# Value pages issued from GpSimd's queue, between its gathers, instead of from SyncE's queue

## The diff under test

Loading a group of pages becomes a helper that takes the queue. SyncE keeps the keys and the small loads. GpSimd issues a value group before every fourth gather, the last group of the sequence before behind the gathers, then the first three of the sequence itself; the last sequence's remaining groups come at the end.

```diff
+            def load_pages(queue, which, b, g):
+
+                n = b * GROUPS + g
+                ring, buf, arrive, free = ((KG, kpage, k_in, k_free), (VG, vpage, v_in, v_free))[which]
+                after(queue, free, n - ring + 1)
+                at = b * PAGES + g * KR
+                _, pages = nc.values_load_multi_w_load_instructions(k.table[0:1, at:at + KR], engines=[queue.engine], min_val=0, max_val=POOL - 1)
+                for i, pg in enumerate(pages):
+                    slot = (n % ring) * KR + i
+                    queue.dma_start(buf[:, slot, :].unsqueeze(1),
+                                    k.cache_fox[bass.ds(pg, 1), :, which, :].rearrange("a p n -> p a n")).then_inc(arrive[n % ring], 16)
+
...
                 for g in range(KG):
-                    load_pages(0, 0, g)
+                    load_pages(sp, 0, 0, g)
                 load_small(0)
                 for b in range(NB):
                     for g in range(GROUPS):
-                        if b and g + VG < GROUPS:
-                            load_pages(1, b - 1, g + VG)
                         if b and g == 3:
                             load_small(b)
                         if g + KG < GROUPS:
-                            load_pages(0, b, g + KG)
+                            load_pages(sp, 0, b, g + KG)
                         elif b < LASTB:
-                            load_pages(0, b + 1, g + KG - GROUPS)
-                        if g + VG >= GROUPS:
-                            load_pages(1, b, g + VG - GROUPS)
+                            load_pages(sp, 0, b + 1, g + KG - GROUPS)
 
                 sp.wait_ge(k_free, NB * GROUPS)
                 sp.dma_start(wout[:, :, :], k.w_out.rearrange("(c p) n -> p c n", p=P)).then_inc(wout_in, 16)
-                for g in range(VG, GROUPS):
-                    load_pages(1, LASTB, g)
...
                 for b in range(NB):
                     after(pool, small_free, b)
                     for n in range(NSLC):
+                        if n % 4 == 0 and b:
+                            load_pages(pool, 1, b - 1, VG + n // 4)
                         at = b * NSLC + n
                         nc.gpsimd.indirect_dma_start(
...
+                    if b:
+                        load_pages(pool, 1, b - 1, GROUPS - 1)
+                    for g in range(VG):
+                        load_pages(pool, 1, b, g)
+                for g in range(VG, GROUPS):
+                    load_pages(pool, 1, LASTB, g)
```

## What the kernel has to compute

```python
def _fox_sample(q, kv, logf, pool_kv, pool_logf, page_table, l):
    k_past = pool_kv[l, page_table, :, 0].reshape(DB, past, FOX_H, HD)
    v_past = pool_kv[l, page_table, :, 1].reshape(DB, past, FOX_H, HD)
    ...
    s_p = jnp.einsum('bqhd,bshd->bhqs', q, k_past).astype(jnp.float32) * scale + a_new[..., :, None] + r_past[..., None, :]
    ...
    p = _masked_softmax(jnp.concatenate([s_p, s_n], axis=-1), m[None, None]).astype(q.dtype)
    o = (jnp.einsum('bhqs,bshd->bqhd', p[..., :past], v_past)
         + jnp.einsum('bhqs,bshd->bqhd', p[..., past:], kv[:, :, 1]))

# selected blocks, in _nsa_sample
kv_sel = pool_slc[l, phys[..., None], rows, :, gi]
```

## The kernel as it stood

| what | value |
|---|---|
| median of 3 runs | 1762.8 us (1754.1 to 1763.29) |
| the profiled execution's own time, its span | 1757.07 us, 1755.3 us |
| granted TensorE clock, mean | 0.862 |
| PE (matmul) busy | 1423.3 us (81%) |
| DVE busy | 701.3 us (40%) |
| POOL busy | 174.8 us (10%) |
| queue q1 (SyncE) | 220.43 MB, 37.7% of 16 engines' span |
| queue q0 (GpSimd) | 17.83 MB, 3.2% |
| waits for value pages at L1594, PE and PEld | 92.9 us and 112.9 us (they overlap) |
| waits for key pages at L1872, DVE | 224.7 us |

### Its profile

How to read it: one execution, slowest core, us unless ns; L and a number is a source line. 1 busy time by engine, 2 the same in 40 slices (tenths; PEclk the granted TensorE clock), 3 DMA queues, 4 the chain that set the end, 5 groups by cost and what they waited for, 6 DMA issues and landing times.

```text
span 1755.3 us, 25192 instructions
## 1 busy us (share of the span) xinstructions
PE 1423.3 (81%) x8870; PEld 1010.8 (58%) x8870; DVE 701.3 (40%) x1100; ACT 257.5 (15%) x681; POOL 174.8 (10%) x157
## 2 busy tenths in 40 slices
PE   2589639999978889888889686969688786968996
PEld 2589528878767755555576452636354444534482
DVE  1343021100024334566575373736355556543202
ACT  0101140110010013444111110101010101000102
POOL 0000001000022000000402212030403040200000
PEclk9799869999995558899999897979889898989868
DMA  8884133121222140000693867769695949485710
GB/s 224 252 267 133 61 118 99 43 80 49 72 70 43 37 169 37 1 1 1 215 313 105 299 225 254 264 226 310 195 326 155 351 128 329 156 296 201 231 60 25
DMA packets 231403, 281.82 MB, mean 161 GB/s; under 512 B 37597, under 2 KB 154870, under 8 KB 230830
## 3 DMA queue, kind: packets, MB, share of 16 engines
q1 hardware_dynamic: 156270, 220.43, 37.7%
q10 hardware_dynamic: 68576, 41.96, 8.5%
q0 software_dynamic: 6432, 17.83, 3.2%
HBM read 273.22 MB, written 11.11 MB: 162 GB/s over the span
## 4 chain that ended last, share of the span: by engine, by line
PE 19%; SPq 14%; issue 10%; DVE 4%; DMA 3%; ACT 0%; ACTq 0%; DVEq 0%
SPq L1484 8%; PE bank L1562 6%; SPq L1481 5%; DMA d_kpage<-in_cache_fox_kv 2%; PE score_banks L1693 2%; PE bank L1681 2%; PE bank L1570 2%; PE score_banks L1652 1%; PE score_banks L1681 1%; PE bank L1594 1%; DVE d_sf L1877 1%; DVE d_kpage L1872 1%; PE score_banks L1580 1%; DMA d_win<-in_x_sample 1%; PE score_banks L1654 1%
## 5 line engine op out<-in xcount | busy, mean ns | idle before, releaser
L1562 PE MATMUL bank<-xnT,e_wg 128*128 128x260 f32 x1152 | 291.4, 412 | 1.4 <-issue 0.8
L1562 PEld LDWEIGHTS bank<-xnT,e_wg 128*128 128x128 f32 x1152 | 233.7, 207 | 80.8 <-issue 40.0
L1872 DVE TENSOR_TENSOR d_kpage<-d_kpage,d_qrow 128x2048 f32<-128x2048 f32 x64 | 145.9, 2289 | 228.8 <-DMA d_kpage<-in_cache_fox_kv 224.7
L570 PE MATMUL score_banks<-xnT,oT 128*128 128x260 f32 (+2 forms) x896 | 201.9, 385 | 9.0 <-DMA oT<-in_w_in 9.0
L1546 POOL DMA_INDIRECT d_slc<-in_cache_nsa_slc,selrow x128 | 141.3, 1104 | 550.6 <-PE score_banks L1654 510.1
L570 PEld LDWEIGHTS score_banks<-xnT,oT 128*128 128x128 f32 (+2 forms) x896 | 164.7, 185 | 41.5 <-DMA oT<-in_w_in 9.3
L1594 PE MATMUL bank<-d_vpage,d_pf 128*8 128x512 f32 x512 | 92.8, 746 | 100.9 <-DMA d_vpage<-in_cache_fox_kv 92.9
L227 PE MATMUL score_banks<-c_cols,c_w 64*64 64x128 f32 (+2 forms) x2560 | 122.6, 258 | 62.2 <-DMA c_w<-in_w_cmp 32.4
L227 PEld LDWEIGHTS score_banks<-c_cols,c_w 64*64 64x64 f32 x2560 | 121.4, 142 | 63.2 <-issue 63.2
L1877 DVE TENSOR_REDUCE d_sf<-d_kpage 128x32 f32<-128x2048 f32 x64 | 145.4, 2279 | 0.0
L1570 PE MATMUL bank<-oT,e_wb 128*128 128x512 f32 x192 | 97.8, 656 | 0.0
(11 more groups left out here) (350 smaller groups left out, 1565.6 us busy)
## 6 DMA issues: line engine op xcount, KB each, us to landing
d_kpage<-in_cache_fox_kv SPq DMA_DIRECT2D x256, 256.0 KB
d_vpage<-in_cache_fox_kv SPq DMA_DIRECT2D x256, 256.0 KB
e_wg<-in_w_in ACTq DMA_DIRECT2D x36, 512.0 KB
c_page<-in_cache_nsa_cmp SPq DMA_DIRECT2D x128, 128.0 KB
oT<-in_w_in SPq DMA_DIRECT2D x13, 1024.0 KB, 5.1
c_page<-in_cache_nsa_cmp ACTq DMA_DIRECT2D x64, 128.0 KB
mt<-in_cache_nsa_cmp ACTq DMA_DIRECT2D x64, 128.0 KB, 3.5
d_mem<-in_cache_mem_kv SPq DMA_DIRECT2D x8, 1024.0 KB, 8.9
```

Source lines behind the costliest of these rows:

```text
L570: last = nc.tensor.matmul(pj[ch.n % 2][i][0:ch.w, 0:NM if ch.mem else TH], w[:, c, ch.off:ch.off + ch.w], rhs, start=c == 0, stop=c == DC - 1)
L1562: last = nc.tensor.matmul(gate_bank[n % 2][:, 0:TH], wg[product % WR][:, c, :], k.xnT[:, c, part * TH:(part + 1) * TH], start=c == 0, stop ...
L1872: nc.vector.tensor_tensor(pages, pages, qrow[:, 0, :].unsqueeze(1).to_broadcast([P, KR, BRW]), ALU.mult).then_inc(k_times, 1)
```

## Forecast, written ahead of the run

The prediction took TensorE's in-order chain to set the end of eight sequences; late gathers cost 85 to 100 us in seven, the end gains some 10, sum +75 to +90 us: 1840 us, range 1775 to 1900.

## Timing with the edit

Change in run time: +1.3%.

| | before | after |
|---|---|---|
| median of 10 runs each | 1758.48 us (1754.1 to 1766.45) | 1784.74 us (1773.49 to 1787.21) |
| ratio to before, 95% interval | | 1.0132 [1.0109, 1.0156] |
| span of the profiled execution | 1755.3 us | 1780.0 us |

The change makes the kernel 1.3% slower (the ratio is that of the means of these runs; the medians differ by 26.3 us, 1.5%). I had forecast slower, but by 4.4% (1840 us, from 1775 to 1900). The measured time stands near the lower end of that range, and the loss is a third of the 77 us forecast.

What follows compares the result with a forecast made beforehand.

Steps and rivals of the forecast that it cites:

- Late gathers delay TensorE: At the transposes of gathered rows: gathers, ready 26 us early before, come late; keys' freed wait doesn't shorten TensorE's chain.
- Six to seven us a value group, gathers 12 to 14 us late: On GpSimd's queue: four groups take 24 to 27 us, gathers 22; last gather issued at 1198 to 1201, against 1186.6.
- The sum: Whole kernel: late gathers cost 85 to 100 us in seven sequences, the end gains some 10; +75 to +90 us.
- The end gains some 10 us: At the kernel's end: SyncE's last loads no longer queue behind values, a gain of some 10 us.
- The strongest other side: GpSimd's queue: 3.5 us a group, gathers end at 1188, half of TensorE's value waits go; about 1715 us; faster 0.15.

## Review

### Why the prediction was right in direction and wrong in size

**The main cause.** The change put the gathers between value groups in one queue that issues in order. Each value group waits for TensorE to free a place, so the gathers, which in one sequence used to end 8 us after the first value group (1160.2 against 1152.1), ended 36 us after it in the same sequence of the changed kernel. TensorE waited 25.3 us for them, in five of seven sequences, at the transposes of the gathered rows, and ran the work behind these five waits at a mean granted clock of 0.87 to 0.90. That the order is the cause was shown by changing it alone: with all 16 gathers put back ahead of the value groups, and the values still on GpSimd's queue, the kernel took 1740.6 us instead of 1784.7, which is 44 us less, and 1.1% less than before the change (ratio 0.9888 [0.9858, 0.9918]). With the gathers put behind value groups 3 to 5 it took 1784.1.

The 44 us are not less waiting. With the gathers first, TensorE waited for value pages instead, and the waits up to the transposes fell only from 130.2 to 126.6 us in seven sequences. Its busy time fell from 527.8 to 486.0 us for the same work: multiplied by the clock granted in it, it is 464.7 and 464.8 us. Between these two orders the clock makes the difference. Against the kernel before, the 24.7 us between the profiled executions are mostly waits: 31.5 us more up to the transposes, 25.3 of them for gathers, and 15.2 us less behind them, with 4.7 us more of busy time and 6.9 us in the first sequence.

**"Late gathers delay TensorE": right.** I had said that the gathers, ready early so far, would come late, and that freeing the keys of their wait doesn't shorten TensorE's own chain. The wait does appear at the transposes, and up to them the chain got longer. Full transfer engines are not what made it longer: taking 4 MB of keys out of that stretch lowered its rate from 285 to 219 GB/s in a sequence and left the time at 1782.6 us (ratio 1.0110 against 1.0132).

**"Six to seven us a value group, gathers 12 to 14 us late": the term that was mis-sized.** I took 1.3 us a page from the spacing of the gathers and added SyncE's 1.6 us for the page numbers. A direct page took 0.55 us, a group 2.2 us, and between gathers the page-number loads cost nothing visible: the next group began as the gather before it ended. Back to back, without gathers, groups came 3.7 us apart. So the last gather ended 36 us after the first value group, not 46 to 49: 2.2 us until the first issue, 9.0 for four groups, 24.8 for the gathers (I had 22). The sum had nothing for the landing of the last gather, 3.9 us (1201.72 to 1205.60). The transposes came 3.8 us later per sequence (26.4 us in seven), not 12 to 14. A rate read from one kind of transfer doesn't price another on the same queue. That the time still fell into my range is due to the range's width.

**What the sum left out.** VectorE, done earlier with its keys, took 15.2 us of waits from the stretch behind the transposes (33.9 to 18.7 us in seven sequences). I had written this gain off. Longer busy time at the lower clock took 9.8 us of it back. With SyncE made to hold its key loads at the old waits again, the kernel took 1796.8 us, another 12 us more.

**The first sequence, which the sum left out too, lost 6.9 us.** Its value loads now go out 30 us earlier, into engines already at 360 GB/s, and delay key group 4 (11.56 us of wait instead of 4.43) and a gate weight (5.42 us). With these value loads held back the sequence took 93.2 us instead of 99.8.

**"The end gains some 10 us": 4.1 us.** SyncE's last small loads went out 7 us after the last sequence instead of 30, and the wait of 1.9 us that stood before the last sums is gone. No row stood behind the 10.

**The strongest other side: its condition held, its result didn't.** I had said that if GpSimd issued a group in 3.5 us, the gathers would end 36 us after the first value group and the kernel would be faster, at 1715 us, because value waits would halve. The gathers did end there, but the waits for values rose from 98.7 to 104.9 us: the groups were 9 us apart, because four gathers stood between two of them. Issued back to back, groups 3 to 5 did halve these waits (46.9 us), and the gathers behind them then cost 86.1 us. The Trainium skill's page "DMA: Bandwidth & Descriptors", section "SWDGE vs HWDGE vs iDMA", states that only one queue or context is allocated for the transfers that GpSimd issues. The trace fits, as gathers and pages are issued strictly one after the other; no run here tests it.

**Left open.** Why one order leaves more of the work to the lower clock. In one sequence of the changed kernel the granted clock stood at 0.50 until 7.2 us after the end of the wait for gathers (3.90 us); in the same sequence with the gathers first it stood there until 3.7 us after the end of a wait for values (15.98 us). Over seven sequences the clock lengthened TensorE's busy time by 63 us with the change and by 21 us with the gathers first. No run changed the clock, or the place of one wait, alone.

### What to carry to other kernels

Before moving transfers to another queue, list what that queue already carries and what each item waits for: work that was ready early becomes as late as the slowest wait put in front of it, and here reversing two kinds of work in one queue was worth 44 us. Put what is ready first in front of what must wait for a place. A wait of the same length is not worth the same everywhere: look at what TensorE does, and at which clock, right behind it.

### What the runs showed of the hardware that I had not expected

- On one queue a direct load of a 256 KB page took GpSimd 0.54 to 0.60 us in all 256 cases of the changed kernel, a gather of 128 rows 1.00 to 3.05 us.
- VectorE's multiply of two operands in on-chip memory stretched gathers but not direct loads. In one sequence of the changed kernel a gather that began at 1171.93, beside a multiply that ran from 1171.08 to 1173.37, took 2.33 us: it ended 0.9 us after the multiply, about a gather's usual 1.00. Four direct pages that began at 1176.86, beside the multiply of 1176.07 to 1178.35, took 2.22 us, no longer than elsewhere. In the whole changed kernel the 18 gathers of selected rows that began inside the keys' multiply took 1.38 to 3.05 us, and 106 of the other 110 at most 1.08; the 29 pages that began inside it took 0.54 to 0.60. The Trainium skill's page "SBUF — State Buffer", section "Who interferes with whom", states that a VectorE instruction with two inputs in that memory contends with a GpSimd instruction that reads it, not with one that only writes it. These rows agree, if the gather is the one that reads (it takes its row numbers from there); no run here takes the two apart.
- TensorE's clock went between its two levels inside one sequence: after a wait of 6.81 us eight value matmuls took 1.90 us, against 1.04 us without one, and a gate product took 4.80 to 4.93 us, against 3.77 us. By the stretch's mean (0.5 is 1.2 GHz, 1.0 is 2.4 GHz) a late wait of 4 us before the transposes left the following 33 us at 0.90: 0.50 until 7.2 us after the wait's end, 1.00 from there on.
